# Two transformer layers with eight routed experts: the experts' weight halves go round fourteen homes instead of sixteen

### What is the reference?

```python
def moe_swiglu(h, router, w_gate, w_up, w_down):
    ...
    out = jnp.zeros_like(h)
    for e in range(N_EXPERTS):
        out = out + combine[..., e:e + 1] * swiglu(h, w_gate[e], w_up[e], w_down[e])
    return out

def reference(x, c, ctx, c_ctx, ada_w, ...):
    for i in range(DEPTH):                      # two layers
        ...
        x = x + gt1 * rmsnorm(y_lat, g_post_mix)   # layer 0: attention + Fourier; layer 1: gated conv
        h_lat = modulate(x, g_pre_ch, sh2, sc2)
        if even:
            y_lat = swiglu(h_lat, e_ffn_gate[e], e_ffn_up[e], e_ffn_down[e])
        else:
            y_lat = moe_swiglu(h_lat, o_router[o], o_exp_gate[o], o_exp_up[o], o_exp_down[o])
        x = x + gt2 * rmsnorm(y_lat, g_post_ch)
    return x
```

### What was edited?

The table that gives each of the 42 positions its home is replaced by plain turns over the fourteen halves of the ring; `acc` and `hT` hold no expert weights any more. The set of units that are loaded by halves becomes 6, 8, 9, 13, 19, 20 instead of 7, 8, 9, 14, 19, 20.

```diff
-HOME = [0, 1, 2, 3, 4, 5, 6, 7, 8, 9, 10, 11, 12, 13, 14, 15,
-        0, 1, 2, 3, 6, 7, 8, 9, 10, 11, 12, 13, 14, 15, 4, 5,
-        6, 7, 8, 9, 10, 11, 12, 13, 14, 15]
+HOME = [p % (2 * RING) for p in range(42)]
 HOMES = max(HOME) + 1
 STAYS = [HOME.count(h) for h in range(HOMES)]
 STAY = [HOME[:p].count(HOME[p]) for p in range(HALVES)]
 LAST_HOME = HOME[HALVES - 1]
-BY_HALVES = [u for u in range(PER_EXPERT) if HOME[2 * u] >= 2 * RING or u in (RING + 1, RING + 2, PER_EXPERT - 2)]
+BY_HALVES = [u for u in range(PER_EXPERT) if HOME[2 * u + 1] == HOME[-1] or u in (RING + 1, RING + 2, PER_EXPERT - 2)]
```

### What does the profiler show before the change?

The page is one execution under the profiler, slowest core; times in us unless marked ns, Lnnn a source line. Parts: engine busy times, 40 slices in busy tenths (PEclk is TensorE's granted clock), DMA queues, the critical chain, the costliest instruction groups (busy, mean ns, idle before and its releaser), DMA issues.

```text
span 1428.7 us, 24611 instructions
## 1 busy us (share of the span) xinstructions
PE 1385.2 (97%) x10446; PEld 967.0 (68%) x10446; DVE 462.6 (32%) x759; ACT 269.0 (19%) x557; POOL 49.2 (3%) x63
## 2 busy tenths in 40 slices
PE   7999999999999999999999999999999999999896
PEld 4456599974698476366499954658994785664762
DVE  3587787778477241111000000111000111110112
ACT  3245321110300132111010000321000221210221
POOL 1000000000100012000000000000000000000000
PEclk9999999999999999999999999999999999999999
DMA  9977666660798689999997586999979999999995
GB/s 377 378 296 310 248 232 238 256 266 0 312 427 343 250 303 420 425 424 421 408 385 268 203 339 263 409 424 427 423 276 394 385 426 423 424 418 427 422 424 240
DMA packets 48684, 490.45 MB, mean 343 GB/s; under 512 B 7220, under 2 KB 7956, under 8 KB 14017
## 3 DMA queue, kind: packets, MB, share of 16 engines
q1 hardware_dynamic: 40288, 468.96, 80.6%
q0 software_dynamic: 6624, 17.08, 3.1%
q10 hardware_dynamic: 1664, 2.75, 0.5%
HBM read 480.83 MB, written 13.26 MB: 346 GB/s over the span
## 4 chain that ended last, share of the span: by engine, by line
PE 85%; DMA 9%; DVE 3%; ACT 1%; issue 1%; SPq 0%; ACTq 0%; DVEq 0%
PE ps L1953 24%; PE ps L1928 15%; PE ps L1995 15%; PE ps L1629 9%; DMA ring<-stream 7%; PE ps L1742 5%; PE ps L1665 4%; PE ps L1394 3%; PE ps L1576 2%; DMA hTe<-ctx_in 2%; PE ps L1911 1%; DVE acc L885 1%; PE ps L1494 1%; PE ps L1456 1%; PE ps L1510 1%
## 5 line engine op out<-in xcount | busy, mean ns | idle before, releaser
L1953 PE MATMUL ps<-ring,hTe 128*64 128x256 f32 (+1 forms) x3328 | 340.1, 383 | 10.3 <-DMA ring<-stream 6.1
L1953 PEld LDWEIGHTS ps<-ring,hTe 128*64 128x64 f32 (+1 forms) x3328 | 226.3, 131 | 104.7 <-issue 18.8
L1316 DVE TENSOR_TENSOR aT<-acc,ps 128x512 f32<-128x512 f32 x112 | 77.0, 688 | 544.7 <-ACT acc L760 544.7
L1995 PE MATMUL ps<-ring,aT 128*32 128x256 f32 (+2 forms) x1120 | 207.2, 508 | 6.4 <-DMA ring<-stream 6.3
L1928 PEld LDWEIGHTS ps<-hTe,ring 128*128 128x128 f32 x1664 | 195.1, 191 | 3.5 <-DMA ring<-stream 2.7
L1928 PE MATMUL ps<-hTe,ring 128*128 128x144 f32 (+1 forms) x1664 | 195.7, 281 | 1.8 <-DMA ring<-stream 1.8
L1995 PEld LDWEIGHTS ps<-ring,aT 128*32 128x32 f32 (+2 forms) x1120 | 81.1, 133 | 125.1 <-issue 102.2
L760 ACT ACTIVATE acc<-ps 128x512 f32<-128x512 f32 x112 | 66.9, 597 | 457.3 <-PE ps L1953 272.0
L885 DVE SCALAR_TENSOR_TENSOR acc<-ring,silu_c,acc 128x1024 f32<-128x1024 f32 x80 | 102.6, 1282 | 2.4 <-DMA ring<-stream 0.5
L1742 PE MATMUL ps<-hT,ring 128*128 128x256 f32 (+1 forms) x480 | 83.9, 337 | 0.0
L1742 PEld LDWEIGHTS ps<-hT,ring 128*128 128x128 f32 x480 | 76.2, 191 | 7.9 <-issue 0.5
(11 more groups left out here) (284 smaller groups left out, 1162.2 us busy)
## 6 DMA issues: line engine op xcount, KB each, us to landing
ring<-stream SPq DMA_DIRECT2D x174, 2048.0 KB, 14.7
ring<-stream SPq DMA_DIRECT2D x48, 1024.0 KB, 16.2
acc<-stream SPq DMA_DIRECT2D x24, 1024.0 KB, 15.5
hT<-stream SPq DMA_DIRECT2D x24, 1024.0 KB, 16.6
y_store<-aT POOLq DMA_DIRECT2D x1, 8192.0 KB, 27.8
acc<-norm_w POOLq DMA_DIRECT2D x4, 512.0 KB, 18.5
y_store<-acc ACTq DMA_DIRECT2D x10, 128.0 KB, 9.3
x<-x_in SPq DMA_DIRECT2D x1, 1024.0 KB, 5.2
```

The costliest lines, as they stand in the source:

```text
L1316: dve.tensor_tensor(aT_e[:, u, :, :], gated_e[:, u % 2, :, :], ps[:, q:q + 2, SEQ:2 * SEQ], ALU.mult).then_inc(e_a, 1)
L1953: last = pe.matmul(to, hTe[:, k, s0:s0 + n], w, start=(k == 0), stop=(k == KD - 1))
L1995: last = pe.matmul(ps[n * r:n * (r + 1), bank, 0:cols], a_T, w[:, part * cols:(part + 1) * cols], start=(j == 0), stop=(j == NFE - 1))
```

### How long did it take before?

| | before |
|---|---|
| time of the profiled execution | 1430.54 us |
| its span | 1428.7 us |
| TensorE matmuls busy | 1385.2 us (97%) |
| VectorE, ScalarE busy | 462.6 us (32%), 269.0 us (19%) |
| mean DMA rate over the span | 343 GB/s |
| DMA rate, 1035 to 1060 us | 260 GB/s |
| DMA rate, 1210 to 1310 us | 421 to 425 GB/s |
| share of the chain that ended last: TensorE, DMA | 85%, 9% |

### What did the forecast say?

TensorE and the weight stream were taken to bound the experts in turns; 3 x 4.9 = 14.7 us, less about 1 us, nothing saved on TensorE: 1432.5 + 13.5 = 1446 us, range 1438 to 1451.

### Did it help?

Run time went up by 1.2%.

| | before | after |
|---|---|---|
| time, median of 4 runs each | 1431.97 us | 1448.68 us (1446.76 to 1450.57) |
| ratio, 95% interval | | 1.0119 [1.0091, 1.0146] |
| span of the profiled execution | 1428.7 us | 1445.8 us |
| TensorE matmuls busy | 1385.2 us | 1389.3 us |
| mean DMA rate over the span | 343 GB/s | 339 GB/s |

A forecast was written before the change was run, and what follows sets the result against it.

The forecast's parts named there:

- The main cause: At the last standstill, the same release admits position 12, not 14: one 2048 KB unit less, stream 4.9 us behind.
- the price is paid once per stretch, three times: First expert, stretch ending with the DMA piece at 949 to 972 us, and last stretch: 3 x 4.9 = 14.7 us.
- the old table's distance of 12 in the down weights: From position 32, the old table's shorter distance falls where the stream is saturated or held back anyway.
- strongest way to no slowdown: Distance 12 limits the stream too; plain turns give back at two of three handovers: about 1437 us (within 0.5%: 0.13).
- three losses of the stream: First expert, stretch ending at 949 to 972 us, and last stretch to 1403 us: 4.9 us each, nothing saved on TensorE.
- The 1 us taken off: About 1 us less than 14.7 us, because the old table itself tightens from 16 to 14 at position 20.
- The stream's part: Three stretches at 4.9 us, 14.7 us, less about 1 us: 13.5 us added to 1432.5 us.

### Why was the prediction right?

**The main cause** is the one forecast: at the end of an expert that keeps TensorE busy, the stream waits for homes, and it stood 16 halves ahead of TensorE before and 14 after. The missing 2048 KB unit is what the next experts, which use weights faster than the stream brings them, lack: 2.1 MB at 426 GB/s is 4.9 us. What shows it is a kernel with all sixteen homes and another table, in which the first fourteen positions of an expert stand 14 behind their last tenants: it took 1442.3 us against 1431.1 of the kernel before. The traces show it too. Ahead of the sixth expert six whole units go out where seven went, and then the queue stands until the last down unit is reached; and over the fifth expert the stream brings 54.5 MB, not 56.4.

**That the price is paid once per stretch, three times, and adds up** was right. By the starts of the experts in the two traces, the stretches up to the third expert, from there to the fifth, and from the sixth to the end grew by 5.2, 4.9 and 5.8 us, where 4.9 each was forecast. TensorE's idle time alone grew by 5.2, 4.4 and 4.4 us in them, 14.0 in all; the forecast was 14.7, less 1. Holding the first expert alone to fourteen halves, with all else as before, cost 4.6 us in the medians (3.3 us in that stretch of its trace) and left the next stretch as it was (253.6 against 253.8 us). The wide experts reset the distance between stream and TensorE, but they don't give back TensorE's lost time.

**That the old table's distance of 12 in the down weights cost almost nothing** was right as well: with it put back into the new kernel the time was 1449.5 us against 1448.7, within the spread of the runs. In the trace it costs 1.8 us, only at the last expert's end. The forecast's strongest way to no slowdown, that plain turns give back at two handovers what they take, fell with this.

**What was missed is the clock.** The prediction's sum has three losses of the stream and no term for TensorE's own speed. But the wait ahead of the fifth expert grew from 1.80 to 2.80 us, and with it the granted clock fell to 0.50 (1.2 of 2.4 GHz) for the 6 us behind it, where it had stayed at 1.00 before. This expert is bound by TensorE, so the lost 2.9 us stay. 22 small transposes in that wait kept the clock at 1.00, and the expert took 150.07 us, as before the change, instead of 152.96. The Trainium skill, TensorE: Matmul & The Clock Gate, Part 1, says that the slow clock is the engine's default and that activity releases it; this trace agrees, at 0.50 after the wait and 1.00 once matmuls had run for some microseconds. The 2.9 us are those of one execution: in the kernel that differs from the new one only by the distance of 12 in the down weights the wait was 2.91 us and the expert took 151.70 us, a loss of 1.6 us.

The clock fell at a second place, which no run isolates. At the start of the seventh expert TensorE waits 4.33 us after the change, and in two waits of 1.30 and 1.42 us before. Windows of 4 us behind the wait, after, and at the same place before:

```profile
1220.00:1224.00 4.00, 4.00 (x26) 2.43 (x27) 0.00 (x0) 0.00 (x0) 0.00 (x0) 0.67 0.97 401
```

```profile
1203.00:1207.00 4.00, 2.77 (x26) 1.58 (x22) 0.55 (x1) 1.88 (x2) 0.00 (x0) 1.00 1.01 416
1207.00:1211.00 4.00, 3.81 (x36) 2.36 (x40) 0.14 (x1) 0.00 (x0) 0.00 (x0) 1.00 1.02 430
```

This fits the 1.4 us by which TensorE's busy time grew from the sixth expert to the end (283.7 to 285.1 us).

**The 1 us taken off** because the old table tightens from 16 to 14 at position 20 was not tested. The last stretch grew by 5.8 us, but TensorE's idle time in it by only 4.4, half a microsecond below the 4.9 of one unit, so the term may be there. The traces of like kernels differ by about 1 us (206.0 and 207.0 us for the same first part), too much to tell. A unit that went out as two halves before (the eighth) goes out whole now and must wait for both its homes; that this costs something was not tried.

In sum: 1446 us was forecast, 13.5 us over before; 1448.7 was measured, 16.7 over. The stream's part was forecast almost as it was measured. The rest is about the size of what the slow clock cost, 1.6 to 2.9 us at the fifth expert; that the total comes out so near is helped by the small size of this missing term.

### What carries over to other kernels?

With an in-order queue of loads, count how far a load stands behind its home's last tenant at each position, and look only at the positions where the queue stands when a stretch bound by compute ends: there each unit less costs its own load time, once for each such stretch that later runs dry. Elsewhere a shorter distance was almost free here (at most 1.8 us, at the very end), and two empty homes behind a blocked position are worth nothing. When a wait of TensorE grows, look at the granted clock behind it, above all where the next stretch is bound by TensorE.

### What did the runs show of the hardware?

Whether the clock falls went with the length of the wait ahead of the same expert: after 1.80 us of idle time, and after 1.97 us in the kernel with the first expert alone held to fourteen, it stayed at 1.00; after 2.80 us it was 0.50 in the next 6 us. In the kernels with the longer waits TensorE had also paused 0.6 to 1.3 us at three down units just before, so the length of the wait was not varied alone. After a wait of 2.91 us (the distance of 12 put back) the clock was 0.65 and 0.78 in the windows of 3 us from 982 and 985 us. With a wait of 4.08 us (the table with sixteen homes) it was 0.72 in the window from 977 to 983 us, and the expert took 151.69 us, less than the 152.96 us behind the shorter wait:

```profile
971.00:977.00 6.00, 1.92 (x11) 0.73 (x8) 0.00 (x0) 1.16 (x2) 0.00 (x0) 1.00 0.99 411
977.00:983.00 6.00, 6.00 (x42) 6.00 (x41) 0.00 (x0) 0.72 (x1) 0.00 (x0) 0.72 1.03 425
```

So the cost of a fall, 1.6 or 2.9 us here, did not grow with the wait that brought it. A fall of this kind was there before the change too, at the start of the second expert behind its wait of 3.38 us, and there no pauses at the down units came first. The windows of 4 us around it, in the kernel before:

```profile
593.00:597.00 4.00, 0.64 (x4) 0.00 (x0) 0.00 (x0) 0.97 (x2) 0.00 (x0) 0.86 1.02 426
597.00:601.00 4.00, 3.98 (x20) 2.27 (x22) 0.00 (x0) 0.91 (x1) 0.00 (x0) 0.50 1.00 414
```

It is there after the change as well (0.80 from 599 to 603 us and 0.77 in the next 4 us), so it is no part of the 2.9 us.
